# A two-layer trunk on eight cores: gate columns, key transposes, early loads and the order of the output product

**Trace summary.** The page is one execution under the profiler, slowest core; times in us unless marked ns, Lnnn a source line. Parts: engine busy times, 40 slices in busy tenths (PEclk is TensorE's granted clock), DMA queues, the critical chain, the costliest instruction groups (busy, mean ns, idle before and its releaser), DMA issues. The chain is left out here.

```text
span 3250.5 us, 42498 instructions; the slowest of 8 cores (3226.6 to 3250.5 us)
## 1 busy us (share of the span) xinstructions
PE 2453.2 (75%) x11949; PEld 1141.5 (35%) x12154; DVE 2251.3 (69%) x2538; ACT 1719.3 (53%) x2573; POOL 1501.5 (46%) x1239
## 2 busy tenths in 40 slices
PE   4378887887777678888888598888887617777765
PEld 0133333333334345555554243333332202232322
DVE  0266768877764467777777148888888847788886
ACT  0154444555432334444444176776766539777883
POOL 1233334444423598777777126656565531222221
PEclk9689999999998899999999799999999758898997
DMA  8457566566548978888886420122543384454542
GB/s 206 159 156 204 188 201 222 161 193 191 171 130 216 218 187 210 220 226 217 222 222 166 85 52 18 26 52 76 187 174 147 146 189 152 165 194 169 188 165 104
DMA packets 447703, 534.58 MB, mean 164 GB/s; under 512 B 265088, under 2 KB 293936, under 8 KB 445936
## 3 DMA queue, kind: packets, MB, share of 16 engines
q1 hardware_dynamic: 434592, 514.68, 53.6%
q0 software_dynamic: 12880, 17.17, 3.2%
HBM read 288.12 MB, written 200.20 MB: 150 GB/s over the span
## 5 line engine op out<-in xcount | busy, mean ns | idle before, releaser
L1241 PE MATMUL psum<-arena 128*128 128x512 bf16 (+1 forms) x1332 | 301.5, 377 | 52.1 <-ACT arena L1328 25.7
L1389 POOL CAST arena<-arena 128x1024 bf16<-128x1024 f32 (+1 forms) x90 | 154.3, 1714 | 299.9 <-DVE arena L1290 299.9
L1726 POOL TENSOR_TENSOR arena<-arena 128x512 f32<-128x512 f32 x80 | 101.6, 1270 | 407.2 <-DVE arena L1639 400.3
L1251 PE MATMUL psum<-arena 128*128 128x512 bf16 (+1 forms) x834 | 215.3, 406 | 98.3 <-DVE arena L1290 97.4
L531 PE MATMUL psum<-arena 128*128 128x512 bf16 x991 | 227.8, 383 | 69.7 <-DVE arena L665 69.4
L577 PE MATMUL psum<-arena 128*128 128x512 bf16 x1023 | 272.6, 418 | 4.0 <-ACT arena L850 1.5
L975 POOL TENSOR_TENSOR arena<-arena 128x1024 bf16<-128x1024 f32 x66 | 152.0, 2304 | 246.7 <-DVE arena L771 126.2
L585 PE MATMUL psum<-arena 128*128 128x512 bf16 (+1 forms) x1088 | 243.1, 375 | 29.3 <-DVE arena L751 23.6
L1304 DVE TENSOR_TENSOR_SCAN arena<-arena 128x1024 f32<-128x1024 f32 (+1 forms) x90 | 253.2, 2813 | 14.9 <-DVE arena L1298 14.0
L478 PE MATMUL psum<-arena 128*128 128x512 bf16 x1054 | 242.5, 384 | 16.8 <-DMA arena<-sb_s 14.3
L962 POOL TENSOR_TENSOR arena<-arena 128x1024 bf16<-128x1024 f32 x66 | 159.2, 2414 | 200.2 <-DVE arena L718 198.9
(11 more groups left out here) (141 smaller groups left out, 5649.8 us busy)
## 6 DMA issues: line engine op xcount, KB each, us to landing
arena<-qk_s SPq DMA_DIRECT2D x66, 512.0 KB, 4.0
arena<-x SPq DMA_DIRECT2D x16, 2048.0 KB, 13.9
qk_s<-arena SPq DMA_DIRECT2D x16, 2048.0 KB, 8.8
arena<-x SPq DMA_DIRECT2D x64, 512.0 KB, 5.5
arena<-ada_w SPq DMA_DIRECT2D x12, 2048.0 KB, 9.3
zc_s<-arena SPq DMA_DIRECT2D x40, 512.0 KB, 2.6
hb_s<-arena SPq DMA_DIRECT2D x40, 512.0 KB, 2.6
arena<-zc_s SPq DMA_DIRECT2D x40, 512.0 KB, 4.5
```

Of the source, the lines that this page charges most:

```text
L1241: m = e.matmul(two(0)[:, a:b], P.WINZ[:, dc, ct * 128:(ct + 1) * 128], HT[:, kk % 2, dc, a:b], start=dc == 0, stop=dc == 7)
L1251: m = e.matmul(two(2)[:, a:b], P.DIAG[:, ct, t, :], ZH[:, kk % 2, ct, a + t:b + t], start=t == 0, stop=t == TAPS - 1)
```

**Old kernel.**

| | before |
|---|---|
| time, median of 3 runs | 3265.08 us (3255.32 to 3445.82) |
| profiled execution | 3252.01 us, span of its slowest core 3250.5 us |
| TensorE busy | 2453.2 us (75%) |
| VectorE busy | 2251.3 us (69%) |
| ScalarE busy | 1719.3 us (53%) |
| GpSimd busy | 1501.5 us (46%) |
| DMA, mean | 164 GB/s |

**Reference program.**

```python
mod = sc @ ada_w[i] + ada_b[i]            # 3 x 1024 columns: shift, scale, gate
sh, scl, gt = jnp.split(mod[:, None, :], 3, axis=-1)
h = modulate(rms_norm(x, norm_pre[i]), sh, scl)
...
# layer 0: gla_mixer
o_f, s_f = gla_scan(q, k, v, log_gate(lr_f, wg_f, bg_f), s0_f)
o_b_rev, s_b = gla_scan(...flipped..., s0_b)
o = rms_norm(o_f + jnp.flip(o_b_rev, 1), norm_w).reshape(bsz, t, GLA_DV)
y = (o * jax.nn.silu(g)) @ w_out
# layer 1: rglru_mixer
z, g = jnp.split(h @ w_in, [LRU_WIDTH], axis=-1)
z = centred_dwconv(z, conv_w, conv_b)
hf, s_f = rglru_scan(z, *p_f, h0_f)
hb_rev, s_b = rglru_scan(jnp.flip(z, 1), *p_b, h0_b)
y = ((hf + jnp.flip(hb_rev, 1)) * jax.nn.silu(g)) @ w_out
...
x = x + gt * rms_norm(y, norm_post[i])
```

**Modification.** The list of the first layer's backward pass now runs each key transpose ("kt") one state ahead. The two gate columns (4 and 5) of layer 0's adaLN product move from the start into the blocks; the other ada steps and the loads of the output weights follow two blocks later, and the first block's transposed loads stand ahead of the load of the next block. In the forward pass the gate product ("g") stands in front of the output product ("y"). In the second layer the gate input weights, the output weights and the first loads of the forward phase are issued during the backward phase, into memory that the phase has finished with.

```diff
     def state_steps(o):
         st = [("kt", o, tt) for tt in range(ntiles(order[o]) - 1, -1, -1)]
-        out = []
-        for s, g in zip(st, chunks(o)):
-            out += [s, ("state", o, g)]
+        out = st[:1]
+        for i, g in enumerate(chunks(o)):
+            out += st[i + 1:i + 2] + [("state", o, g)]
         return out
...
+    STATE_AT = {2: [0.3, 2.7, 5.0, 9.6], 4: [0.3, 2.7, 4.9, 7.3, 9.5, 11.9, 14.1, 17.0]}
...
-        states = at([0.3, 1.8, 4.9, 6.4, 9.5, 11.0, 14.1, 15.6], state_steps(o - 1) if o else [])
+        states = at(STATE_AT[ntiles(order[o - 1])], state_steps(o - 1)) if o else []
...
-        if 1 <= o <= 6:
-            st.append(("ada", 1, o - 1))
-        elif o in (7, 8):
-            st.append(("wout", o - 7))
+        if o == 0:
+            st.append(("aw", 4))
+        elif o <= 8:
+            st.append(("ada",) + divmod(o + 3, 6))
+        elif o <= 10:
+            st.append(("wout", o - 9))
...
-    steps = [("load", 0)] + sq_steps(0) + [("ada", 0, ch) for ch in range(6)] + mod_steps(0) + [("load", 1)] + tr_steps(0)
+    steps = [("load", 0)] + sq_steps(0) + [("ada", 0, ch) for ch in range(4)] + mod_steps(0) + tr_steps(0) + [("load", 1)]
...
             fwd.append(("s16", c))
+        if c + 1 < NCH:
+            fwd.append(("g", c + 1))
         if 1 <= c <= NCH:
             fwd.append(("y", c - 1))
         if c < NCH:
             fwd.append(("og", c))
         if c >= 3:
             fwd.append(("h1p", c - 3))
-        if c + 1 < NCH:
-            fwd.append(("g", c + 1))
...
-        for ch in range(5):
+        for ch in range(4):
             e.dma_start(out=AWB[ch], in_=P.ada_w[0, :, ch * 512:(ch + 1) * 512].rearrange(
...
+            if what == "aw":
+                q.wait_ge(adp, 0, 0)
+                load_aw(4)
+                continue
...
+        if zi == npair - 1:
+            steps.append(("wing", npair - 1))
+        if cj == npair - 4:
+            steps.append(("near", npair - 1))
...
+            if what == "wing":
+                q.wait_ge(zps, j, 1)
+                for dc in range(8):
+                    e.dma_start(out=P.WING[:, dc, :], in_=P.lwin[dc * 128:(dc + 1) * 128, LW:2 * LW]).then_inc(*P.wing_in.dma(dc))
+                continue
...
-                for dc in range(8):
-                    e.dma_start(out=P.WING[:, dc, :], in_=P.lwin[dc * 128:(dc + 1) * 128, LW:2 * LW]).then_inc(*P.wing_in.dma(dc))
+                for ct in range(NCT):
+                    e.dma_start(out=P.NWO[:, ct, :], in_=P.lwout[ct * 128:(ct + 1) * 128, :]).then_inc(*P.wout_in.dma(ct))
...
+            if what == "near":
+                q.wait_ge(cps, 39, 1)
+                for G in range(2):
+                    for p in range(2):
+                        c0, t0 = group_tiles(G)[2 * p], slice(2 * p, 2 * p + 2)
+                        e.dma_start(out=P.NZ16[:, G, t0, 0:CTX], in_=P.zhx_s[c0:c0 + 2].rearrange("c p t -> p c t")).then_inc(
+                            *P.nz16_in[G][p].dma(G))
...
+                q.wait_ge(zps, j, 1)
+                q.wait_ge(st_ht[0], 8)
+                q.wait_ge(st_ht[1], 7)
+                e.dma_start(out=P.NHT[:, 0], in_=P.htn_s[0]).then_inc(*P.nht_in.dma(0))
+                for yi in range(3):
+                    e.dma_start(out=P.NLX[:, yi, :], in_=P.x1n[:, yi, :]).then_inc(*P.nlx_in[yi].dma(yi))
                 continue
```

More of the change, by code:

```diff
@@ L268, in gla_layer @@
            QK.rearrange("p a b c d -> p (a b c d)").bitcast(F32).rearrange("p (a b) -> p a b", a=8),
-           HT.rearrange("p s a b c -> p (s a b c)").bitcast(F32).rearrange("p (a b) -> p a b", a=8), AW]
+           None, AW]
     AR.reset(inner)
@@ L543, in pe @@
                 q.wait_ge(cvs)
-                q.wait_ge(aw_in[5 if li else ch], li, ch)
-                aw = AWB[ch] if li == 0 else AW
+                slot = ch if li == 0 and ch < 4 else 5
+                q.wait_ge(aw_in[slot], li, ch)
+                aw = AWB[slot]
                 for dc in range(8):
@@ L550, in pe @@
                 continue
-            if what in ("load", "sq", "mod", "tr", "ln", "scan", "eb", "cb", "store", "storev", "wout"):
+            if what in ("load", "sq", "mod", "tr", "ln", "scan", "eb", "cb", "store", "storev", "wout", "aw"):
                 continue
@@ L707, in dve @@
                 continue
-            if what in ("load", "sq", "tr", "ln", "eb", "cb", "v", "store", "storev"):
+            if what in ("load", "sq", "tr", "ln", "eb", "cb", "v", "store", "storev", "aw"):
                 continue
@@ L825, in act @@
                 continue
-            if what in ("load", "ada", "wout", "mod", "tr", "lr", "scan", "qk", "kt", "state", "store", "storev"):
+            if what in ("load", "ada", "wout", "mod", "tr", "lr", "scan", "qk", "kt", "state", "store", "storev", "aw"):
                 continue
@@ L1038, in forward, with load_aw @@
                             *st_h1[par].dma(*((c,) if i else ())))
+        def load_aw(k):
+            li, ch = divmod(k, 6)
+            e.dma_start(out=AW, in_=P.ada_w[li, :, ch * 512:(ch + 1) * 512].rearrange(
+                "(dc p) n -> p dc n", p=128)).then_inc(*aw_in[5].dma(li, ch))
         def load_wout(half):
@@ L1051, in sp @@
                 k = li * 6 + ch
[L1052 to L1055, removed]
                 if k:
@@ L1072, in sp @@
                                 in_=P.rows_s[0][1:2, 0:2 * D].broadcast_to([128, 2 * D])).then_inc(*mb_in.dma(1))
-                if (li, ch) == (0, 5) or li and ch < 5:
+                if 4 <= k < 11:
                     q.wait_ge(adp, li, ch)
[L1075 to L1078, removed]
+                    load_aw(k + 1)
+                elif k == 11:
                     q.wait_ge(adp, 1, 5)
                     load_wout(0)
+                continue
+            if what == "aw":
+                q.wait_ge(adp, 0, 0)
+                load_aw(4)
                 continue
@@ L1106, in sp @@
                     q.wait_ge(qkp, o - 2, 1, 3)
-                else:
-                    q.wait_ge(adp, 0, 4)
                 q.wait_ge(st_h[tt % 2], o, tt)
@@ L1157, in lru_phases @@
     P.WGF = [flat[:, g * 2560:(g + 1) * 2560].rearrange("p (a b c) -> p a b c", a=2, b=5) for g in range(2)]
+    P.wout_in = Sig(P, "lru_f", "lwout_in")
     P.wing_in, P.wgf_in = Sig(P, "lru", "wing_in"), Sig(P, "lru", "wgf_in")
     inner = AR.mark()
+    P.NHT = AR.alloc([2, 8, BLK], BF16)
+    P.NLX = AR.alloc([3, D], F32)
+    P.NSS = AR.alloc([16], F32)
+    P.NWO = AR.alloc([NCT, D], BF16)
+    AR.reset(inner + 53344)
+    P.NZ16 = AR.alloc([2, 4, BLK], BF16)
+    P.NZ32 = AR.alloc([2, 4, BLK], F32)
+    P.nend = AR.mark()
+    AR.reset(inner)
+    NS = lambda name: Sig(P, "lru_f", name)
+    P.nht_in, P.nlx_in = NS("ht_in0"), [NS("ldx%d" % i) for i in range(3)]
+    P.nz16_in, P.nl_in = [[NS("lz_in%d%d" % (i, j)) for j in range(2)] for i in range(2)], [[NS("lg_in%d%d" % (i, j)) for j in range(2)] for i in range(2)]
     lru_backward(P)
@@ L1354, in pool @@
             what, j = step[0], step[1]
-            if what not in ("halo", "conv", "exp", "weights"):
+            if what not in ("halo", "conv", "exp", "weights", "wing"):
+                continue
[3 more added lines that the diff above has]
+                    e.dma_start(out=P.WING[:, dc, :], in_=P.lwin[dc * 128:(dc + 1) * 128, LW:2 * LW]).then_inc(*P.wing_in.dma(dc))
                 continue
@@ L1419, in sp @@
                 continue
-            if what == "weights":
+            if what in ("weights", "wing"):
+                continue
+            if what == "near":
[5 more added lines that the diff above has]
+                            *P.nz16_in[G][p].dma(G))
+                        if G == 0:
+                            e.dma_start(out=P.NZ32[:, G, t0, 0:CTX], in_=P.zcx_s[c0:c0 + 2].rearrange("c p t -> p c t")).then_inc(
+                                *P.nl_in[G][p].dma(G))
+                q.wait_ge(zps, j, 1)
[4 more added lines that the diff above has]
+                    e.dma_start(out=P.NLX[:, yi, :], in_=P.x1n[:, yi, :]).then_inc(*P.nlx_in[yi].dma(yi))
                 continue
@@ L1465, in lru_forward @@
     WGF, WING, wgf_in, wing_in = P.WGF, P.WING, P.wgf_in, P.wing_in
[L1466 to L1469, removed]
+    HT, WOUT, LZ16, LZ32 = P.NHT, P.NWO, P.NZ16, P.NZ32
+    NX = 3
+    LX = P.NLX
+    SSY, RSY = P.NSS[:, 0:2], P.NSS[:, 8:10]
+    AR.reset(P.nend)
     LHB = AR.alloc([2, 4, BLK], F32)
@@ L1474, in lru_forward @@
     HG = AR.alloc([2, NCT, BLK], BF16)
[L1475 to L1478, removed]
     assert AR.off <= P.WTOP
@@ L1531, in p2_steps @@
         return st + (load_steps(G + 2, 1) if n == 4 else load_steps(G + 2, 0) + load_steps(G + 2, 1))
-    steps = [("ht", 0)] + [(w, G, p) for G in range(2) for p in range(2) for w in ("load16", "load")]
+    steps = [("ht", 0)] + [(w, G, p) for G in range(2) for p in range(2) for w in ("load16", "load")] + [("gp1",)]
     pend, ready = [], []
@@ L1716, in pool @@
```

(11 more changed lines are left out.)

**Forecast.** The prediction took TensorE to set the pace in the first layer's backward pass, stalled mainly by VectorE's key copies. Its terms, 60 + 27 + 24 + 5 = 116 us off 3265 us, gave 3149 us, range 3085 to 3210.

**Outcome.** Run time went down by 1.1%.

The changed kernel takes 3225.95 us (median of 4 runs, 3218.92 to 3240.81) against 3265.08 us for the kernel before (median of three of its four runs, 3255.32 to 3273.25). The ratio is 0.9888, with a 95% interval of 0.9852 to 0.9924: 1.1% faster. The forecast was 3149 us, with a range of 3085 to 3210.

What follows compares the result with a forecast made beforehand.

Steps and rivals of the forecast that it cites:

- The term of 60 us in the backward pass: First layer's backward pass: transposes one state ahead remove about 112 us of TensorE waiting, new waits return nearly half; 60 us gained.
- The 27 us at the start: Start: modulation no longer waits behind two gate columns and a second load; about 27 us gained, moved products costing later blocks little.
- The 24 us at the handover: Second layer's handover: loading early frees TensorE from a context load queued behind weights; about 24 us gained.
- The 5 us in the forward pass: First layer's forward pass: gate product hides the output product's 52.6 us wait, but the stall mostly moves; 5 us gained.
- The prediction's way to the other side: Forward norm factor comes later, holding VectorE 1.5 us more in each of 66 chunks; backward gain shrinks to 30 us: 3283 us.

**Why the prediction was wrong.**

**Main cause.** The kernel gained 1.1% in place of the forecast 3.6% because the backward pass of the first layer, in which I saw the largest gain, became 48.5 us longer (849.9 to 898.4 us). GpSimd copies each state for memory before VectorE may update it. The change moved the last state of each block from place 15.6 to 17.0 in the list of steps, and so its copy behind the norm factor of the block after next (16.2), a small step of GpSimd that waits for ScalarE's squares. GpSimd goes through its steps in order, so the copy of the last state waited there, VectorE waited for the copy (8.65 us in the block looked at), and the query multiplies behind it came late. The norm factor had waited for ScalarE in the kernel before too (31.5 us over six of them), but there the copy stood ahead of it. Two runs show the cause from both sides. Putting only that copy back in front of the norm factor, which alters GpSimd's order and no other, took 36.1 us off the pass. With the other states at their old times, moving the last state alone from 15.6 to 17.0 added 48.0 us. That second move alters TensorE's order as well, but the added time stands in the 13 blocks in which GpSimd's order changed; the two in which only TensorE's changed became shorter.

The runs add up to the whole, each taken from one profiled execution: 849.9 us before, 23.1 us more with the rest of the change and the old order of the states, 24.4 us less with the transposes ahead, 48.0 us more with the last state late, 1.8 us more with the other states at their new times: 898.4 us.

The Trainium skill, page "PSUM — Partial Sum Buffer", section "Engine vs sequencer instructions", calls the queues of ScalarE, VectorE and GpSimd strict FIFO. The trace agrees: a 0.19 us instruction that waits 7.08 us holds a copy, started at 744.71 us, whose input had been there since 738.05 us.

**The term of 60 us in the backward pass** is the step that failed. It said that TensorE's wait in front of the state products (107.2 us over most of the pass) "should go almost entirely", about 112 us, and that new waits of VectorE would take back nearly half. I discounted for VectorE alone, without following each engine's queue at the new times; GpSimd's queue, which held the copy, is not in the sum. The wait did not go either. With the old order it was 47.0 us over 300 us; with transposes ahead and states at their old times it was 46.3 us, mostly for the update of the state before. Transposes ahead then gained 24.4 us, and the traces put most of that down to value products that ran faster (272.7 to 257.0 us) and only 6.6 us to less waiting. The size was wrong as well. With the copy back in front of the norm factor, and a store no longer stuck in SyncE's queue behind transposed loads, the pass took 838.1 us, 34.9 us below the 873.0 us of the old order with everything else changed; TensorE's idle time was 28.3 us lower (189.2 to 160.9). That is the most that any run got out of transposes ahead, and it holds the moved loads too.

**The 27 us at the start** were right: 26.8 us. But "the moved products cost later blocks little" was wrong. With the states in their old order and everything else changed, the backward pass took 873.0 us, 23.1 us above before, so nearly all of the gain at the start was given back there. Eight adaLN products in the blocks took TensorE 56.2 us in that run, six took 42.2 us before: 14.0 us. The two blocks that got a product more grew by 6.7 and 8.3 us. The other 8 us are spread over the pass and were not traced further, and no run put the products alone back.

**The 24 us at the handover** were right: 23.0 us, with the first gate product no longer behind a context load.

**The 5 us in the forward pass** were too few: 21.5 us. That the stall moves was right: the wait of the output product went (52.6 to 0.0 us), that of the transposes behind it rose (34.5 to 70.8 us), VectorE's wait for the norm factor rose (52.1 to 81.4 us). But I did not price the part that goes for good: TensorE's waits over about 50 chunks, with 6.9 us in front of the products that feed the state, fell from 94.0 to 70.8 us. This, like start and handover, is read from the two traces; no run undid it alone.

The prediction's way to the other side was a norm factor of the forward pass that comes late and holds VectorE there; that pass became shorter all the same. What set the result was another norm factor of GpSimd, in the backward pass, where the prediction named none.

**What to carry to other kernels.**

When a list of steps feeds several in-order queues, moving a step also moves it past steps of engines that one was not thinking of. List, for each engine, what the step now stands behind, and what that waits for: a wait that cost nothing as long as nothing urgent stood behind it can become the path. A move that changes the order of one queue alone tells most about a cause. And when a suspected wait is taken away and nothing changes, it may lie behind another one: here moving four loads behind the second state was worth 3.7 us with the norm factor in front of the copy, and 24.2 us once it was out of the way.

**What the runs showed of the hardware.**

TensorE was slower after waits, not only idle in them. Windows of one block each, before and then after (length, then busy us and count of TensorE, its weight loads, VectorE, ScalarE and GpSimd, then granted clock, DMA share and GB/s):

```profile
679.00:724.00 45.00, 36.36 (x174) 16.57 (x175) 36.19 (x42) 24.85 (x32) 19.70 (x11) 0.96 0.61 187
```

```profile
699.00:750.00 51.00, 40.17 (x177) 17.15 (x178) 36.49 (x42) 24.64 (x32) 19.73 (x10) 0.90 0.54 159
```

The granted clock is a mean of two levels, 1.2 and 2.4 GHz. It fell from 0.96 to 0.90, and nearly the same work (174 and 177 instructions) kept TensorE busy 3.8 us longer (36.36 and 40.17 us). The low-rank product of the changed kernel at 749.75 us, behind a wait of 2.36 us, took 3.54 us, with a granted clock of 0.52, almost all at the lower level. With the copy back in front of the norm factor TensorE did not wait there; at 713.15 us the same product took 1.90 us, with a granted clock of 1.00. The Trainium skill, page "TensorE: Matmul & The Clock Gate", section "What's actually happening", describes the throttled state as the default that activity lifts. These rows agree: the product behind a wait ran at 0.52, the one that did not wait at 1.00.
